# Memory rows in three pieces, halved first weight tiles, later token turns and a plain fp32 value pair at the start of a transformer layer

## The edit

The memory rows are loaded in three pieces, and the first three weight tiles in halves, so that the key steps 0 to 2 run half by half. The constants are split in two loads, and the pieces of `x` are queued between ring tiles, so that piece 3 and the later ones are queued behind ring tiles that wait for a slot. Each `x_turn` is done one key step later than before (after step k+2, with step numbers from 0), and the sums and the spread of the norms of `x` two steps later (after steps 13 and 15). ScalarE's loop stores and takes a turned piece before it squares and splits the next piece of `x`. The first pair of value tiles is used as it lies, in plain fp32, without a split, so GpSimd splits no value tile of the memory any more; the scaled memory rows (`mn_f`) move to two of the four split places, and the order of the places is turned by two. The value tiles of the differential heads 0 and 1 come in the ring right behind the query tile of head 0, ahead of the dilated value tiles. The ring pieces that the diff does not show (places of split tiles) follow from these.

```diff
@@ -110,15 +110,20 @@
 def is_split(n):
     if n < W_DIL:
-        return n >= W_MEM + NK
+        return n >= W_MEM + NK + 2
     if n < W_DIFF:
         return (n - W_DIL) % 9 in (0, 6)
     return n < W_GATE and (n - W_DIFF) % 6 not in (1, 5)
-SPLIT_TILES = ([n for n in range(W_MEM + NK, W_DIL)] + [dil_tile("k", 0, h) for h in range(DIL_H)] + [dil_tile("v", 0, h) for h in range(DIL_H)]
+SPLIT_TILES = ([n for n in range(W_MEM + NK + 2, W_DIL)] + [dil_tile("k", 0, h) for h in range(DIL_H)] + [dil_tile("v", 0, h) for h in range(DIL_H)]
                + [n for n in range(W_DIFF, W_GATE) if is_split(n)])
 SPLIT_NO = {n: i for i, n in enumerate(SPLIT_TILES)}
+
+
+def place_of(i):
+
+    return (i + SPLIT // 2) % SPLIT
 def ring_order():
@@ -130,10 +135,10 @@
     order += [("w", dil_tile("v", 0, h)) for h in range(DIL_H)]
     order.append(("w", W_DIFF))
     order += [("x", b) for b in range(NB)]
-    order.append(("w", W_DIFF + 1))
+    order += [("w", W_DIFF + i) for i in (1, 2, 3)]
     for h in range(DIL_H):
         order += [("w", dil_tile("v", g, h)) for g in (1, 2)]
-    return order + [("w", n) for n in range(W_DIFF + 2, W_TAIL)]
+    return order + [("w", n) for n in range(W_DIFF + 4, W_TAIL)]
 RING = ring_order()
@@ -151,10 +156,11 @@
 GATES_EARLY = 4
-X_AFTER = 1
+X_AFTER = 2
+HALVED = 3
 MEM_BANKS = 3
-BY_POOL, BY_DVE, BY_ACT = 2, NK, NK + 2
+BY_DVE, BY_ACT = NK - 2, NK
 TURN_BLOCK = 32
 PARTS = P // TURN_BLOCK
@@ -381,7 +387,7 @@
         mem_v = view(8 * S, 2 * D).rearrange("p (j e) -> p j e", j=2)
         o_flat = o_all[:, :, :].rearrange("p a b -> p (a b)")
-        _, mn_f = phase(("gap9", [P, ATTN + RAW * D + 2 * SPLIT * D + NK * S - NK * MEM]), ("mn_f", [P, NK, MEM]))
+        _, mn_f = phase(("gap9", [P, ATTN + RAW * D]), ("mn_f", [P, NK, MEM]))
         _, mem_sqs = phase(("gap8", [P, ATTN + RAW * D + 2 * SPLIT * D + 2 * NK * S - NK * MEM]), ("mem_sqs", [P, NK, MEM]))
         xt_st = [view(4 * S + S * i, S).rearrange("p (b d) -> p b d", b=NB) for i in range(2)]
         lam_rows = o_flat[:, 2 * MEM:2 * MEM + 4 * 64].rearrange("p (i e) -> p i e", i=4)
...
@@ -501,22 +508,22 @@
         def by_act(i):
-            return BY_POOL <= i < BY_ACT
+            return i < BY_ACT
         def rounded(i):
             if by_act(i):
-                return w_rounded_act, i - BY_POOL + 1
+                return w_rounded_act, i + 1
             return w_rounded, sum(not by_act(j) for j in range(i + 1))
         def by_dve(i):
-            return BY_POOL <= i < BY_DVE
+            return i < BY_DVE
         def ready(i):
             if by_dve(i):
-                return w_ready_dve, i - BY_POOL + 1
+                return w_ready_dve, i + 1
             return w_ready, sum(not by_dve(j) for j in range(i + 1))
         def by_part(queries):
@@ -603,29 +610,46 @@
                 sp.dma_start(dl_raw_h, bias_dil_halo).then_inc(dil_table_in, 16)
             def load_mem(i):
-                k = slice(i * NK // 2, (i + 1) * NK // 2)
+                k = (slice(0, 2), slice(2, 4), slice(4, NK))[i]
                 sp.dma_start(mem_x[:, k, :], mem[k].rearrange("k p m -> p k m")).then_inc(mem_in[i], 16)
-            sp.dma_start(col[:, :], columns).then_inc(const_in, 16)
+            def first_half(n):
+
+                sp.dma_start(raw[:, n, 0:NK // 2], w_stream[n][:, 0:NK // 2]).then_inc(w_first[n], 16)
+
+            def second_half(n):
+                sp.dma_start(raw[:, n, NK // 2:NK], w_stream[n][:, NK // 2:NK]).then_inc(w_in[n], 16)
+
+            sp.dma_start(col[:, 0:C_GATE], columns[:, 0:C_GATE]).then_inc(const_in, 16)
             load_mem(0)
-            fill_ring(0)
+            first_half(0)
             load_mem(1)
-            fill_ring(1)
+            first_half(1)
+            first_half(2)
+            load_mem(2)
+            for n in range(HALVED):
+                second_half(n)
             sp.dma_start(idn[:, :], ident).then_inc(idn_in, 16)
             load_x(0)
-            fill_ring(2)
+            fill_ring(3)
             load_x(1)
+            fill_ring(4)
+            load_x(2)
+            fill_ring(5)
+            load_x(3)
+            sp.dma_start(col[:, C_GATE:], columns[:, C_GATE:]).then_inc(cols_in, 16)
             sp.dma_start(lam_rows.rearrange("p i e -> p (i e)"), lambdas).then_inc(lam_in, 16)
-            fill_ring(3)
-            load_x(2)
-            load_x(3)
-            fill_ring(4)
+            fill_ring(6)
             load_x(4)
-            for k in range(len(x_slot), NK):
-                fill_ring(k)
-                load_x(k)
+            fill_ring(7)
+            load_x(5)
+            fill_ring(8)
+            fill_ring(9)
+            load_x(6)
+            fill_ring(10)
+            load_x(7)
             to_own = RING_AT["w", dil_tile("q", 1, 0)] + RAW
-            for i in range(NK, to_own):
+            for i in range(NK + 3, to_own):
                 fill_ring(i)
             sp.wait_ge(pj_ready, FILL["dk", DIL_H - 1] + 1)
...
@@ -737,11 +761,8 @@
             pool.wait_ge(const_in, 16)
             copy_own(0)
             root(mem_rt, mem_ms, 1, mem_root)
-            for k in range(1, NK - 2):
+            for k in range(1, NK):
                 copy_own(k)
-            for i in range(BY_POOL):
-                split(SPLIT_TILES[i])
-                copy_own(NK - 2 + i)
             root(x_rt, x_ms, 1, x_root)
             for i, n in enumerate(SPLIT_TILES):
                 if i >= BY_DVE:
...
@@ -840,15 +861,20 @@
             pe.wait_ge(const_ok, 4 + DIL_H)
-            def mem_keys(n):
+            def mem_keys(n, rows):
                 key = ("mk", n)
-                pe.wait_ge(*loaded(W_MEM + n))
-                wait_bank(key)
-                for k in range(NK):
+                if rows.start == 0:
+                    wait_bank(key)
+                if rows.stop == NK:
+                    pe.wait_ge(*loaded(W_MEM + n))
+                else:
+                    pe.wait_ge(w_first[n], 16)
+                for k in range(rows.start, rows.stop):
                     if n == 0:
                         pe.wait_ge(mem_scaled, k + 1)
                     last = pe.matmul(pj(key, MEM), raw_tile(W_MEM + n)[:, k, :], mn_f[:, k, :], start=(k == 0), stop=(k == NK - 1))
-                last.then_inc(pj_ready, 1)
+                if rows.stop == NK:
+                    last.then_inc(pj_ready, 1)
             def mem_sums():
                 pe.wait_ge(mem_sum, 3)
...
@@ -896,18 +922,30 @@
             def mem_values(v, j):
                 key = ("mv", v, j)
+                if v == 0:
+                    wait_bank(key)
+                    for i in range(2):
+                        n = W_MEM + NK + i
+                        if j == 0:
+                            pe.wait_ge(*loaded(n))
+                        for k in range(NK):
+                            last = pe.matmul(pj(key, 2 * P)[:, i * P:(i + 1) * P], mn_f[:, k, j * P:(j + 1) * P], raw_tile(n)[:, k, :],
+                                             start=(k == 0 and i == 0), stop=(k == NK - 1), skip_group_check=True)
+                    last.then_inc(pj_ready, 1)
+                    return
+                pe.wait_ge(mem_lo, 1)
                 for i in range(0 if j else 2):
-                    pe.wait_ge(*ready(2 * v + i))
+                    pe.wait_ge(*ready(2 * v - 2 + i))
                 wait_bank(key)
                 values_by_token(pj(key, 2 * P), mn_hi, mn_lo, slice(j * P, (j + 1) * P), W_MEM + NK + 2 * v).then_inc(pj_ready, 1)
-            under = {2: mem_sums, 3: mem_rows_spread, 11: x_sums, 13: x_rows_spread}
+            under = {2: mem_sums, 4: mem_rows_spread, 13: x_sums, 15: x_rows_spread}
+            for n in range(HALVED):
+                mem_keys(n, slice(0, NK // 2))
             for n in range(2 * NK):
                 if n < NK:
-                    mem_keys(n)
+                    mem_keys(n, slice(NK // 2 if n < HALVED else 0, NK))
                 else:
-                    if n == NK:
-                        pe.wait_ge(mem_lo, 1)
                     mem_values((n - NK) // 2, n % 2)
                 if n in under:
                     under[n]()
...
@@ -1381,9 +1419,9 @@
                         dve.wait_ge(mem_sum, i)
                     dve.tensor_tensor(mem_sqs[:, 0:half, :], mem_sqs[:, 0:half, :], mem_sqs[:, half:2 * half, :], ALU.add).then_inc(mem_sum, 1)
-            LOW_AT = {NK: (2, 3), NK + 2: (4,), NK + 3: (5,), NK + 4: (6,), NK + 5: (7,)}
+            LOW_AT = {NK: (0, 1), NK + 2: (2,), NK + 3: (3,), NK + 4: (4,), NK + 5: (5,)}
             for n in range(2 * NK):
-                if n < NK // 2:
+                if n <= NK // 2:
                     dve.wait_ge(pj_ready, FILL["mk", n] + 1)
                     dve.tensor_copy(mem_k[:, n, :], pj(("mk", n), MEM)).then_inc(pj_free, 1)
                 elif n < NK:
...
@@ -1407,13 +1445,13 @@
```

(62 more changed lines are left out.)

## The program it belongs to

```python
def rmsnorm(x, g):
    x32 = x.astype(jnp.float32)
    y = x32 * lax.rsqrt(jnp.mean(x32 * x32, axis=-1, keepdims=True) + EPS)
    return (y * g.astype(jnp.float32)).astype(x.dtype)
...
    # one layer; x (1, 1024, 1024), mem (1, 256, 1024)
    h = rmsnorm(x, mix_norm_g[l])
    proj = h @ w_in[l]
    dq, dk, dv, sq, sk, sv, gcols = jnp.split(proj, SPLIT_POINTS, axis=-1)
    ...
    o_diff = diff_attention(...)   # 8 heads, two 64-wide softmax maps each
    o_dil = dilated_mixer(...)     # 3 groups x 4 heads, 129 strided keys per query
    g_diff, g_dil = jnp.split(jax.nn.sigmoid(gcols + b_gate[l]), 2, axis=-1)
    y = g_diff * (o_diff @ w_branch_diff[l]) + g_dil * (o_dil @ w_branch_dil[l])
    x = x + y @ w_out[l]
    hq = rmsnorm(x, cross_norm_g[l])
    mn = rmsnorm(mem, mem_norm_g[l])
    q = (hq @ w_cq[l]).reshape(B, S, X_HEADS, X_HD)
    mk, mv = jnp.split(mn @ w_ckv[l], 2, axis=-1)
    ...                            # cross-attention of 4 heads into the memory
    x = x + o @ w_co[l]
    h = rmsnorm(x, ffn_norm_g[l])
    a, b = jnp.split(h @ w_up[l], 2, axis=-1)
    a = causal_dwconv(a, conv_w[l], conv_b[l])
    x = x + (jax.nn.gelu(a, approximate=False) * b) @ w_down[l]
return rmsnorm(x, final_norm_g)
```

## Where the time went without the edit

| what | value |
|---|---|
| time, median of 3 (lowest to highest) | 746.59 us (745.74 to 755.67) |
| time of the profiled execution | 744.94 us |
| its span, slowest core (of 732.0 to 743.1 us) | 743.1 us |
| TensorE matmul busy, share of the span | 699.0 us, 94% |
| VectorE / ScalarE / GpSimd busy | 345.8 / 206.9 / 182.6 us |
| TensorE busy from 0 to 10, 30 to 40, 40 to 50, 60 to 70 us | 1.97, 6.13, 7.61, 6.68 of 10 us |
| granted TensorE clock from 40 to 50, 60 to 70, 70 to 80 us | 0.66, 0.83, 0.73 |
| mean clock of the slowest core | 0.977 |

### Its profile

The page is one execution under the profiler, slowest core; times in us unless marked ns, Lnnn a source line. Parts: engine busy times, 40 slices in busy tenths (PEclk is TensorE's granted clock), DMA queues, the critical chain, the costliest instruction groups (busy, mean ns, idle before and its releaser), DMA issues.

```text
span 743.1 us, 12161 instructions; the slowest of 8 cores (732.0 to 743.1 us)
## 1 busy us (share of the span) xinstructions
PE 699.0 (94%) x5049; PEld 647.5 (87%) x5049; DVE 345.8 (47%) x746; ACT 206.9 (28%) x447; POOL 182.6 (25%) x117
## 2 busy tenths in 40 slices
PE   5978998999999979999999999999997999999996
PEld 4868897999979968898889888899997979999985
DVE  1867242234637215545546454452220232667675
ACT  5566102342231003222132121322101123434343
POOL 2360430433600150070061041000100002444452
PEclk9989899999999999999999999999998999999999
DMA  8979689803607661020111102006899968898970
GB/s 251 324 204 231 180 220 281 240 1 82 175 18 224 185 198 57 1 114 1 58 69 46 57 1 114 30 13 204 256 318 324 324 230 276 269 320 286 319 236 29
DMA packets 43542, 125.65 MB, mean 169 GB/s; under 512 B 3936, under 2 KB 15072, under 8 KB 42976
## 3 DMA queue, kind: packets, MB, share of 16 engines
q1 hardware_dynamic: 34592, 117.54, 51.3%
q10 hardware_dynamic: 8896, 7.34, 3.5%
HBM read 118.05 MB, written 6.82 MB: 168 GB/s over the span
## 4 chain that ended last, share of the span: by engine, by line
PE 76%; DMA 11%; ACT 4%; DVE 3%; issue 2%; SPq 2%; POOL 1%; DVEq 0%; POOLq 0%; ACTq 0%
PE ps L1220 13%; PE ps L809 7%; PE ps L892 5%; PE ps L893 5%; PE ps L894 5%; PE ps L791 4%; PE ps L793 4%; PE ps L792 4%; DMA tail_raw<-w_stream 4%; DMA x_by_token<-attn 4%; PE ps L965 3%; PE ps L1031 3%; PE ps L823 2%; PE ps L1069 2%; PE ps L952 2%
## 5 line engine op out<-in xcount | busy, mean ns | idle before, releaser
L1220 PEld LDWEIGHTS ps<-xg,tail_raw 128*128 128x128 f32 x832 | 96.3, 190 | 1.4
L1220 PE MATMUL ps<-xg,tail_raw 128*128 128x130 f32 x832 | 97.2, 275 | 0.0
L672 POOL TENSOR_SCALAR w_hi<-raw 128x1024 fp32r<-128x1024 f32 x24 | 29.3, 1222 | 227.2 <-PE ps L894 123.1
L892 PE MATMUL ps<-w_hi,h_hi 128*128 128x256 f32 x256 | 73.4, 287 | 4.2 <-POOL w_lo L674 4.2
L893 PE MATMUL ps<-w_lo,h_hi 128*128 128x256 f32 x256 | 73.2, 286 | 0.0
L894 PE MATMUL ps<-w_hi,h_lo 128*128 128x256 f32 x256 | 73.1, 286 | 0.0
L809 PE MATMUL ps<-h_own,raw 128*128 128x130 f32 x576 | 68.2, 275 | 1.3 <-DVE qp_lo L1480 1.0
L809 PEld LDWEIGHTS ps<-h_own,raw 128*128 128x128 f32 x576 | 66.6, 190 | 2.6 <-issue 2.1
L674 POOL TENSOR_TENSOR w_lo<-raw,w_hi 128x1024 fp32r<-128x1024 f32 x26 | 64.8, 2494 | 11.5 <-ACT w_hi L1861 9.5
L762 POOL TENSOR_TENSOR d_lo<-tail_raw,d_hi 128x1024 fp32r<-128x1024 f32 x22 | 52.9, 2404 | 52.5 <-ACT d_hi L2168 52.5
L1806 DVE TENSOR_TENSOR mm<-cv,ab 128x128 f32<-128x128 f32 x22 | 48.5, 2203 | 29.5 <-ACT cv L2161 29.5
(11 more groups left out here) (296 smaller groups left out, 1465.5 us busy)
## 6 DMA issues: line engine op xcount, KB each, us to landing
tail_raw<-w_stream SPq DMA_DIRECT2D x102, 512.0 KB, 7.6
raw<-w_stream SPq DMA_DIRECT2D x84, 512.0 KB, 6.4
x_by_token<-attn ACTq DMA_DIRECT2D x8, 512.0 KB, 8.4
wk<-w_stream SPq DMA_DIRECT2D x8, 512.0 KB, 10.9
raw<-x_by_token SPq DMA_DIRECT2D x8, 512.0 KB, 5.2
attn<-x SPq DMA_DIRECT2D x6, 512.0 KB, 9.9
attn<-mem SPq DMA_DIRECT2D x2, 512.0 KB, 7.0
x_more<-x SPq DMA_DIRECT2D x2, 512.0 KB, 15.0
```

Source lines behind the costliest of these rows:

```text
L892: pe.matmul(out_ap, hi[:, k, tokens], w_hi[:, place, k, :], start=(k == 0), stop=False)
L1220: last = pe.matmul(ps[:, pair_bank(key), j * Q:(j + 1) * Q], raw_tile(n)[:, k, :], source[:, k, :], start=(k == 0), stop=(k == NK - 1))
```

## Forecast, written ahead of the run

The prediction took a chain through the stores of turned x, not TensorE's work, to bound the kernel at the start. It summed 746.6 + 4.5 - 2.5 to about 748.5 us and predicted 748, 8 in 10 between 737 and 755.

## Measured

The kernel now needs 1.2% more time.

The changed kernel takes 752.96 us (median of 6 runs; lowest 752.13) against 745.32 us for the kernel before (median of 6). The medians are 7.6 us apart. The ratio is 1.012, with a 95% interval of 1.0073 to 1.0167: slower, clear of noise and under 2%.

A forecast was written before the change was run, and what follows sets the result against it.

The forecast's parts named there:

- Three terms of the forecast sum: Whole kernel: 746.6 us, plus 4.5 at the first dilated key step, minus 2.5 in the differential stage, about 748.5 us.
- The first half of the cause: Before the first dilated key step: the late spread uncovers ScalarE's copy and rounding and GpSimd's low part, +4 to +5 us.
- The start gains nothing: Memory start: the first matmul, about 2 us earlier, is lost; the second value pair starts near 65 us, 64.43 before.
- the wait that was named: Start of the kernel: ScalarE waits for the first store of turned x, its queue being full of loads.
- the predicted 42: Start of the kernel: the first store of turned x lands at about 42 us again.
- The plain fp32 value pair: First pair of memory values: removes GpSimd's two splits, which nothing waited for.
- The gain in the differential stage: Differential stage: 4.2 us wait for the values' low part goes, dilated product waits some 3 us: -2 to -3 us.
- its terms for the moved steps: End of the memory values: +4 to +5 us for the late spread; no price for the moved sums.

## Review

### Why the prediction had the direction right and the size too small

The prediction was 748 us (737 to 755), slower by a few microseconds; measured were 753 us against 745.3. The loss comes from two small steps of TensorE, the sums and the spread of the norms of `x`, each moved back by two steps of the memory's keys and values: with both put back in the changed kernel, the mean span of the cores is 736.5 us against 736.7 us for the kernel before on the same chip. Three terms of the forecast sum were off, all to the same side, and the time is inside the range only because the range was wide.

**The first half of the cause was named, and its price was too low.** The prediction said that the spread of the norms of `x`, done only after the last value step, lays open a chain: ScalarE copies the row, rounds the first dilated key tile, and GpSimd makes its low part, while TensorE idles 4.5 us and then runs 1.5 us long at half clock, less the 0.9 us that it used to wait behind the spread: +4 to +5 us. The trace shows 5.07 us of idling and a granted clock of 0.50 for the 5 us behind it; the dilated key steps take 14.3 us in place of 12.5 (from the first product to the start of the last). With the sums at their old step and the spread alone left late, the dilated keys end 8.2 us later than with both at their old steps. So the term was 8.2 us, not 4 to 5. The idling (4.4 us more than the 0.67 us there was) and the clock behind it (about 1.8) were sized nearly right; the deduction was wrong. With the spread gone from in front of the last value pair, the wait there does not go: it grows from 1.04 to 1.91 us, because the spread had itself covered a part of VectorE's low part, and the pair then takes 7.4 us in place of 5.9 (medians of the cores; on one of them the granted clock is 0.66 over the pair's first 5 us).

**One term was missing.** The sums moved too, and the prediction put no price on that. They take 3.85 us of TensorE, and before they lay where VectorE was still busy with the low part for the third value pair. Now TensorE waits 4.20 us for VectorE there. Behind that pair the sums cover less, the 1.91 us that TensorE waits before the fourth pair when they are not there. With only the sums put back, the dilated keys end 2.7 us sooner.

Together these are the whole loss. With both steps moved in the kernel before, and nothing else, the mean span is 743.9 us, 7.2 us more; at the end of the dilated keys they cost 7.3 us there and 10.9 in the changed kernel. A part of that difference is the wait before the third pair, 1.8 to 2.2 us by core there and 3.2 to 5.8 in the changed kernel: the later turns give VectorE one more piece of `x` to do before it, which the prediction did not see. The rest was not followed further.

**The start gains nothing, as predicted, and the wait that was named holds it.** The prediction held that the earlier first matmul is lost in ScalarE's wait for the first store of turned `x`. TensorE does start sooner (5.75 against 8.03 us on the slowest cores, 7.8 against 8.8 in the median of the cores), and the second value pair still starts at 64.34 against 64.43 us. ScalarE's timeline in the changed kernel:

```profile
23.61 0.39 ACTq L1931 DMA_DIRECT2D x_by_token<-attn  x1
...
43.94 1.02 ACT L1926 ACTIVATE attn<-ps 128x1024 f32<-128x1024 f32 x1 [12.99 <-DMA x_by_token<-attn]
```

The store is issued at 23.61 us and its buffer is free again at 43.94. On the slowest core before it was 41.22; over all cores that step starts at 38.4 us before and 43.7 after (medians), and at 41.4 to 43.0 in the other runs with the changed start. So the store lands near the predicted 42, but the prediction took that for no change. With the old start it was 38.4, and 36.8 where only the two steps were moved, so the changed start makes it some 3 to 6 us later, for a reason that no run isolates. The second pair is not later for it, since its roundings come one piece of `x` earlier: they begin at 60.65 us after and 60.88 before (slowest cores). The view of the DMA queues from 24 to 44 us (packets, MB, share of the engines) shows what the store runs beside:

```profile
q1 hardware_dynamic: 1731, 5.49, 88.6%
q10 hardware_dynamic: 1432, 0.72, 12.0%
```

The loads of SyncE's queue take 88.6% of the engines' time, the stores of ScalarE's queue 12.0%; the fastest of the eight stores lands in 3.6 us, the slowest in 20.7. The Trainium skill says, in "DMA: Bandwidth & Descriptors", section "Queues, rings and completion order", that each DMA engine takes turns between the queues it has work for, a packet at a time. The trace does not settle whether that is what slows the store: the two queues move 1731 packets of 3.2 KB and 1432 of 0.5 KB (MB by packets), but in the same stretch of the kernel before 1357 and 2386. No run here changed the loads or the size of the packets, so that the loads make the store slow is a reading of the trace and not shown. That the wait holds the start was shown by giving the stores a third buffer, with the sums and the spread at their old steps: the second pair starts at 59.4 us in place of 62.5, and the kernel takes 737.3 us beside 739.4 to 740.0 with two buffers on the same chip. Which part of the new start (memory rows, halved tiles, later turns) gives or takes what was not tested one by one.

**The plain fp32 value pair shows no gain, as predicted.** It took GpSimd's two splits away, and TensorE's waits before the second pair are for VectorE's low part, 3.36 us after and 3.32 before (slowest cores). No run had this part alone.

**The gain in the differential stage was less than half of what was predicted.** The prediction took -2 to -3 us from earlier value tiles: a wait of 4.2 us gone, one of about 3 us new. The prediction went by the slowest core: over the cores the waits before were 2.4 to 4.2 us, with a median of 2.8, and the new ones, for the first dilated value tiles, are 1.0 to 3.8 us, with a median of 1.8. From the first differential key step to the values of head 0 the cores need 57.7 us after against 58.7 us before (medians), so the stage gains about 1 us. With the ring order alone put back it is 58.8 us.

So the sum was off in its terms for the moved steps, 8.2 + 2.7 us where 4 to 5 us stood, and by about 1.5 us in the gain. Some 1.6 us of the delay came back behind the dilated keys, up to the first differential key step.

### What to carry to other kernels

A small step in TensorE's order can be worth its place twice: it starts a chain on other engines that needs work behind it as cover, and it is itself cover for whoever is late at that point. Before moving one, list what follows from it and what other engines do under it; here 5 us of small work moved by two steps cost 7 to 10 us, and the rest of the change gave nothing that the time shows (736.5 against 736.7 us). And an earlier start is worth nothing in front of a wait that does not move: look first at what ends the next wait of the chain.

### What the runs showed of the hardware beyond expectation

The idle 5 us before the first dilated key step cost about 1.8 us more through the clock, which stayed at 0.50 for 5 us of steady matmuls (101.2 to 106.2 us). After the sums, 16 matmul instructions of one column each in 3.85 us, the clock is at 0.50 as well, from 86.78 to 92.48 us, though TensorE did not idle (busy us of TensorE's matmuls and weight loads, VectorE, ScalarE and GpSimd, then granted clock, DMA share, GB/s):

```profile
86.78:92.48 5.70, 5.70 (x28) 5.70 (x29) 0.36 (x2) 0.00 (x0) 1.67 (x1) 0.50 0.19 77
```

The first 3 us after the sums are at 0.50 to 0.63 on every core of every kernel here.

With the third buffer, the issue of the third store took 7.19 us on core 1 and 3.6 to 7.2 us by core, while two stores were still under way; the issue of the fourth took 0.4 to 3.7, all others 0.4. ScalarE's own work went on beside it:

```profile
31.61 7.19 ACTq L1932 DMA_DIRECT2D x_by_token<-rstd_x  x1
32.42 2.20 ACT L1916 ACTIVATE h_hi<-x_more,col 128x1024 fp32r<-128x1024 f32 x1
```
